# A Conv stage with four gate chunks at its end, its LayerNorm results in PSUM, and conv_out fed by pairs of tiles

## The chip, the cores and the metric

The kernel runs on one core of one Trainium2 chip. The metric is the device time of one execution in microseconds (us); smaller is better. TensorE multiplies matrices, VectorE, ScalarE and GpSimd work elementwise, and SyncE issues the DMAs. The profile names them PE, DVE, ACT, POOL and SP.

## The reference

The program is a stack of a Conformer convolution block, an HGRN2 block, and a hybrid attention layer with cross-attention and a feed-forward part, on 256 tokens of 2048 features in fp32. The change touches the first block and what feeds the second:

```python
def conformer_conv(h, w_in, dw, dw_b, ln_g, ln_b, w_out):
    u = h @ w_in
    a, b, z = jnp.split(u, 3, axis=-1)
    v = a * jax.nn.sigmoid(b)
    pad = CONV_WIDTH // 2            # CONV_WIDTH = 31
    v = lax.conv_general_dilated(v, dw[:, None, :], window_strides=(1,), padding=[(pad, pad)],
        dimension_numbers=("NWC", "WIO", "NWC"), feature_group_count=WIDTH) + dw_b
    v = jax.nn.silu(layer_norm(v, ln_g, ln_b))
    return (v * jax.nn.silu(z)) @ w_out
...
x = x + conformer_conv(rms_norm(x, conv_norm), ...)      # then hgrn2_mixer, then the second block
```

`layer_norm` takes mean and variance over all 2048 features, so its first result needs the last feature of the convolution.

## The kernel before

Activations lie feature-major: 16 tiles of 128 features on the partitions, 256 tokens in a row (`KT` = 16, `T` = 256). Weights come as a stream of 381 chunks of 1 MB, one chunk for each 128 output features with all 2048 inputs. fp32 precision is made from pieces: ScalarE rounds a chunk into its high half (`HI<-RAW`, `split_hi`, L293), VectorE or GpSimd subtracts it for the low half (`LO<-RAW,HI`, `split_lo` L300, `split_lo_pool` L307), and TensorE adds high*high, high*low and low*high. In the Conv stage that is `product3` (L324 to L326), 48 matmuls a chunk; elsewhere `product` (L315 to L318), whose high pass carries both halves of the operand `HX`.

Chunks live in a ring of four: `LO` lies in the place of `RAW`, `HI` in a ring of its own. SyncE issues the load of chunk c when chunk c-4 has been multiplied (`mm_done`). `split_hi` of chunk c waits for its load and for the same `mm_done`; `gemm` of c waits for `lo_ready` and for its PSUM bank. Results use two banks `G` in turn (`NG` = 2), so the matmuls of chunk c+2 wait until the result of c has been taken (`g_free`). Each engine runs its instructions in the order written, so whatever an engine waits for also holds what is queued behind.

**Conv stage**, chunks 0 to 47. For each feature tile ft there are three chunks, in this order: b, a, z. ScalarE takes b (`SG`, sigmoid, L603), VectorE multiplies a by it into the padded buffer `VP` (L660). ScalarE makes the first three of the 31 taps (L591), VectorE the other 28 (L645, three running sums, two of them in one PSUM bank) and joins them into `CV` (L667, L668). ScalarE squares `CV` (L583), TensorE adds up `CV` and its square over the features with a matrix of ones, two matmuls a tile (`conv_sums`, L574 and L576). ScalarE takes z (`SZ`, Silu, L616). GpSimd makes the low half of two chunks in three, VectorE that of the third, between `VP` and the taps.

**LayerNorm and handover.** After the sums of tile 15 VectorE makes mean and variance (`MU`, `VA`, L674 to L680), ScalarE the inverse root by `Ln` and `Exp` (L623, L625), and then four groups of four tiles go through: centre (L689), normalise (L693) on VectorE, Silu (L630) on ScalarE, gate with `SZ` (L697) on VectorE, high part of `HX` (L633) on ScalarE, low part (L436) on VectorE. `gemm_two` multiplies each group into chunks 48 and 49 at once as it comes.

**conv_out**, chunks 48 to 63, is a `Project`: for every chunk c it splits chunk c+2 and then adds the result of c to `X` (L523, L525), and keeps the sum of squares for the next norm. The hgrn stage starts at chunk 64. On VectorE the split of c+2 stands ahead of the eviction of c, on ScalarE ahead of the square of chunk c-1's result.

Of the kernel before, what the change touches and what calls it, by code (L numbers as in the profile page):

```python
# [21 lines left out]
P = 128  # L22
T = 256
# [50 lines left out]
H_CONV, H_CONVY, H_HG, H_HGY, H_MIX, H_MEM, H_MIXY, H_CROSS, H_CO, H_FF = [4 * n for n in range(9)] + [33]  # L74
# [121 lines left out]
def build(nc, x_in, mem_in, stream, vectors, constants, out):  # L196
    with ExitStack() as ctx:
# [42 lines left out]
        AFTER_HN = at.at  # L240
        CV = at("CV", [P, KT, T])
# [8 lines left out]
        VA = at("VA", [P, T])  # L250

# [80 lines left out]
        def gemm(pe, c, r, kt=KT, operand=None, paired=True, last_ready=None):  # L332
# [13 lines left out]
        def gemm_two(pe, c, r, h, paired=True):  # L346

            for g in range(KT // GRP):
                pe.wait_ge(h_ready, h + g + 1)
                for m in range(2):  # L350
# [3 lines left out]
                    for k in range(g * GRP, (g + 1) * GRP):  # L354
                        if paired:
                            mm = product(halves(r + m), c + m, k, HX, k, k == 0, k == KT - 1)
                        else:
                            mm = product3(gres(r + m), c + m, k, HX, k, k == 0, k == KT - 1)
                    if g == KT // GRP - 1:
# [96 lines left out]
        class Project:  # L456
# [4 lines left out]
            def __init__(self, c0, r0, n, fill, kt=KT, operand=None, ready=0, aside=(None, None, None)):  # L461
                self.aside = aside
# [6 lines left out]
            def pe(self, pe):  # L469
                if self.operand:  # L470
                    pe.wait_ge(ff_lo, self.ready - 1)

                def tiles(i, first):
                    for j in range(4):
                        if first and j < 2 and self.fill is not None:
                            if j == 0:
                                gemm_two(pe, At(self.c0), At(self.r0), self.fill)
# [16 lines left out]
            def act(self, act):  # L494
# [5 lines left out]
                def tiles(i, first=False):  # L500
                    for j in range(4):
                        if first and j == 2 and self.aside[1]:
                            self.aside[1](act)
                        split_hi(act, At(self.c0 + j + 2, 4, i))
                        if self.n and not (first and j == 0):
                            square(At(self.r0 + j - 1, 4, i), At(j - 1, 4, i))
                tiles(0, True)
                with act.Fori(1, 4 - self.ends) as i:
                    tiles(i)
                if self.ends:  # L510
                    tiles(3)
# [3 lines left out]
            def dve(self, dve):  # L515
                def tiles(i, first=False):
                    for j in range(4):
# [3 lines left out]
                        split_lo(dve, c + 2)  # L521
# [14 lines left out]
                with dve.Fori(apart, 4 - self.ends) as i:  # L536
                    tiles(i)
                if self.ends:
                    tiles(3)
# [6 lines left out]
        conv_out = Project(C_CONVO, R_CONVO, norm_hg, H_CONVY)  # L546
# [6 lines left out]

        def conv_pe(pe):
            def tiles(i, first):
                for j in range(4):
                    for m in range(3):
                        n = 3 * j + m
                        if not (first and n < 2):
                            gemm(pe, At(C_CONV + n, 12, i), At(R_CONV + n, 12, i), paired=False)  # L560
                        elif n == 0:
                            gemm_two(pe, At(C_CONV), At(R_CONV), H_CONV, False)
                    if not (first and j == 0):
                        conv_sums(pe, At(j - 1, 4, i))
            tiles(0, True)
            with pe.Fori(1, 4) as i:
                tiles(i, False)
            conv_sums(pe, At(KT - 1))
# [9 lines left out]

        def conv_act(act):
# [1744 lines left out]
```

## Time and profile before

| what | value |
|---|---|
| median of three runs | 2484.73 us (2484.51, 2484.73, 2488.1) |
| profiled execution | 2490.92 us, of which 2489.1 us is the span of the trace |
| TensorE busy | 2354.1 us (95%) |
| VectorE, ScalarE, GpSimd busy | 1611.3, 1282.4, 148.3 us |
| loads of weights | 381 of 1024 KB, all issued by SyncE |
| chain that ended last | 88% TensorE, 4% VectorE, 4% ScalarE |

The profile is one execution. The share of busy time says which engine carries the program; which wait ends last at a given place is read from the waits and the timeline. The granted clock of TensorE (1.00 is full) is listed beside the busy time of a stretch. A busy TensorE is not one at its peak.

### The profile page before, as it was taken

How to read it: one execution, taken by the hardware profiler on the slowest of the kernel's cores; microseconds unless marked ns; L12 is line 12 of the kernel's file. 1: busy time of each engine (PE TensorE's matmuls, PEld its weight loads, DVE VectorE, ACT ScalarE, POOL GpSimd, SP SyncE). 2: the span in 40 equal slices, each digit the busy share in tenths (PEclk: the TensorE clock that was granted, in tenths of full speed). 3: DMA queues.
4: the chain of work that ended last, by engine and by line, in shares of the span. 5: the costliest groups of instructions: out<-in, count | busy, mean ns of one | idle time of the engine just before them, and what ended most of it. 6: DMA issues, size and time to landing. Idle time of an engine off the chain costs nothing.

```text
span 2489.1 us, 38787 instructions
## 1 busy us (share of the span) xinstructions
PE 2354.1 (95%) x14320; PEld 2083.0 (84%) x14320; DVE 1611.3 (65%) x2314; ACT 1282.4 (52%) x1381; POOL 148.3 (6%) x36
## 2 busy tenths in 40 slices
PE   7999969899999999989899988987999999999999
PEld 6999958688888888878788866876888888888888
DVE  5878786666766676667566655664655556555566
ACT  5566553566666566445566665444443333333433
POOL 2545500000000000000000000000000000000000
PEclk8999989899999999999999988998999999999999
DMA  6444425344444443445444422541455555555556
GB/s 242 180 170 174 177 99 191 122 167 153 163 157 156 154 161 144 168 152 204 162 160 152 152 85 68 186 152 68 152 185 186 187 192 192 187 186 186 188 200 219
DMA packets 56863, 409.48 MB, mean 165 GB/s; under 512 B 6304, under 2 KB 6432, under 8 KB 7840
## 3 DMA queue, kind: packets, MB, share of 16 engines
q1 hardware_dynamic: 56736, 407.82, 45.6%
q8 instruction: 76, 1.25, 0.2%
q14 instruction: 51, 0.42, 0.1%
HBM read 405.70 MB, written 2.10 MB: 164 GB/s over the span
## 4 chain that ended last, share of the span: by engine, by line
PE 88%; DVE 4%; ACT 4%; issue 3%; DMA 1%; DVEq 0%; SPq 0%; ACTq 0%
PE G L317 23%; PE G L316 22%; PE G L315 11%; PE G L318 11%; PE G L324 4%; PE G L326 3%; PE G L325 3%; DMA RAW<-stream_dram 1%; ACT HI L293 1%; PE A L802 1%; DVE LO L300 1%; PE A L829 1%; PE A L789 1%; DVE HN L417 1%; PE A L804 0%
## 5 line engine op out<-in xcount | busy, mean ns | idle before, releaser
L293 ACT ACTIVATE HI<-RAW 128x2048 fp32r<-128x2048 f32 x381 | 728.5, 1915 | 840.4 <-DMA RAW<-stream_dram 835.7
L300 DVE TENSOR_TENSOR LO<-RAW,HI 128x2048 fp32r<-128x2048 f32 x349 | 799.4, 2291 | 349.6 <-ACT HI L293 346.6
L317 PE MATMUL G<-HX,HI 128*128 128x512 f32 x2184 | 886.1, 406 | 58.9 <-DVE HX L436 34.9
L316 PE MATMUL G<-HX,HI 128*128 128x512 f32 x2184 | 871.2, 399 | 0.0
L315 PE MATMUL G<-HX,LO 128*128 128x256 f32 x2184 | 612.9, 281 | 0.0
L318 PE MATMUL G<-HX,LO 128*128 128x256 f32 x2184 | 611.0, 280 | 0.0
L315 PEld LDWEIGHTS G<-HX,LO 128*128 128x128 f32 x2184 | 415.0, 190 | 101.3
L318 PEld LDWEIGHTS G<-HX,LO 128*128 128x128 f32 x2184 | 416.7, 191 | 92.0
L317 PEld LDWEIGHTS G<-HX,HI 128*128 128x128 f32 x2184 | 420.3, 192 | 68.7 <-DVE HX L436 38.1
L316 PEld LDWEIGHTS G<-HX,HI 128*128 128x128 f32 x2184 | 414.3, 190 | 0.0
L324 PE MATMUL G<-HX,HI 128*128 128x256 f32 x768 | 222.0, 289 | 8.9 <-DVE HX L436 7.5
L325 PE MATMUL G<-HX,HI 128*128 128x256 f32 x768 | 218.6, 285 | 0.0
L326 PE MATMUL G<-HX,LO 128*128 128x256 f32 x768 | 218.5, 285 | 0.0
L645 DVE SCALAR_TENSOR_TENSOR A<-VP,VEC,A 128x256 f32<-128x256 f32 x432 | 172.5, 484 | 4.7 <-ACT A L591 4.7
L307 POOL TENSOR_TENSOR LO<-RAW,HI 128x2048 fp32r<-128x2048 f32 x32 | 148.1, 4627 | 172.0 <-DVE LO L300 127.8
L324 PEld LDWEIGHTS G<-HX,HI 128*128 128x128 f32 x768 | 148.7, 194 | 10.2 <-DVE HX L436 7.9
L325 PEld LDWEIGHTS G<-HX,HI 128*128 128x128 f32 x768 | 148.8, 194 | 0.4
L326 PEld LDWEIGHTS G<-HX,LO 128*128 128x128 f32 x768 | 148.7, 194 | 0.0
L316 PE MATMUL G<-FX,HI 128*128 128x512 f32 x352 | 139.2, 396 | 0.0
L317 PE MATMUL G<-FX,HI 128*128 128x512 f32 x352 | 139.1, 395 | 0.0
L523 DVE TENSOR_TENSOR X<-X,G 128x256 f32 (+1 forms) x96 | 40.3, 420 | 138.9 <-PE G L316 138.9
L315 PE MATMUL G<-FX,LO 128*128 128x256 f32 x352 | 98.0, 278 | 0.0
(332 smaller groups left out, 2306.1 us busy)
## 6 DMA issues: line engine op xcount, KB each, us to landing
RAW<-stream_dram SPq DMA_DIRECT2D x381, 1024.0 KB, 4.8
X<-x_dram SPq DMA_DIRECT2D x4, 512.0 KB, 5.7
MB<-mem_dram SPq DMA_DIRECT2D x1, 2048.0 KB, 22.5
out_dram<-X SPq DMA_DIRECT2D x4, 512.0 KB, 7.9
CON<-constants_dram SPq DMA_DIRECT2D x1, 981.0 KB, 17.1
VEC<-vectors_dram SPq DMA_DIRECT2D x1, 623.5 KB, 18.3
VEC<-vectors_dram SPq DMA_DIRECT2D x1, 280.0 KB, 8.2
CON<-constants_dram SPq DMA_DIRECT2D x1, 64.5 KB, 1.9
```

What stands on the lines that cost most here:

```text
L293: nc.scalar.activation(HI[:, c.slot(RING), :], RAW[:, c.slot(RING), :], ACT.Copy).then_inc(hi_ready, 1)
L300: nc.vector.tensor_tensor(LO[:, c.slot(RING), :], RAW[:, c.slot(RING), :], HI[:, c.slot(RING), :].bitcast(F32), ALU.subtract).then_inc(lo_ ...
L307: nc.gpsimd.tensor_tensor(LO[:, c.slot(RING), :], RAW[:, c.slot(RING), :], HI[:, c.slot(RING), :].bitcast(F32), ALU.subtract).then_inc(lo_ ...
L315: nc.tensor.matmul(res[:, 1, :], wl, both[:, k, 0, :], start=False, stop=False)
L316: return nc.tensor.matmul(res, wh, both[:, k, :, :], start=False, stop=last)
L317: nc.tensor.matmul(res, wh, both[:, k, :, :], start=first, stop=False)
L318: return nc.tensor.matmul(res[:, 1, :], wl, both[:, k, 0, :], start=False, stop=last)
L324: nc.tensor.matmul(res, wh, both[:, k, 0, :], start=first, stop=False)
L325: nc.tensor.matmul(res, wh, both[:, k, 1, :], start=False, stop=False)
L326: return nc.tensor.matmul(res, wl, both[:, k, 0, :], start=False, stop=last)
L523: nc.vector.tensor_tensor(tile(X, ft), tile(X, ft), gres(r), ALU.add).then_inc(x_half, 1)
L645: return nc.vector.scalar_tensor_tensor(out, src, w, acc, ALU.mult, ALU.add)
```

## The change

1. *Order of the Conv chunks* (`conv_place`). b and a of every tile go as before, but the z chunks are numbered apart: the first twelve follow one each after the a chunk of three tiles in four, and the last four (`Z_LATE`) come after all b and a chunks, as chunks 44 to 47. The stream in DRAM keeps its order; SyncE picks the chunk by `CONV_ORDER`. The two sum matmuls of a tile stand in the middle of a later chunk (`within`), and the stage is written out without loops.
2. *Splits.* GpSimd makes the low half of chunks 2 to 50, VectorE none of them.
3. *LayerNorm.* ScalarE takes `Sqrt` with its table loaded ahead, VectorE a `reciprocal`. The mean, the inverse root and the results of Silu lie in PSUM (`MUP`, `RRP`, `gated_tile`), so each VectorE operation there has one input in PSUM.
4. *Handover.* Pairs of tiles (`TWOS`) instead of groups of four, into an operand of its own, `HXB`, at the end of SBUF. The halves of chunks 48 to 50 and the last three gates are placed between the pairs.
5. *conv_out* splits three chunks ahead (`ahead=3`) instead of two.
6. *Memory input* `MB` (2 MB) is loaded in four pieces between the loads of chunks 67 and 80, not at the start.

```diff
+def conv_place(ft, m):
+    q, j = divmod(ft, 4)
+    if m < 2:
+        return 11 * q + (0, 2, 5, 8)[j] + m
+    if ft >= KT - Z_LATE:
+        return 3 * KT - KT + ft
+    q, j = divmod(ft, 3)
+    return 11 * q + (4, 7, 10)[j]
...
+CONV_ORDER = {conv_place(ft, m): 3 * ft + m for ft in range(KT) for m in range(3)}
...
+                if within and k == within[0]:
+                    within[1](pe)
...
-        conv_out = Project(C_CONVO, R_CONVO, norm_hg, H_CONVY)
+        conv_out = Project(C_CONVO, R_CONVO, norm_hg, H_CONVY, operand=HXB, ahead=3)
...
+            for ft in range(KT):
+                if ft:
+                    project(ft, 0, sums(ft - 2))
+                    project(ft, 1)
+                else:
+                    gemm_two(pe, conv_chunk(0, 0), conv_result(0, 0), H_CONV, False)
+                if z_after(ft) is not None:
+                    project(z_after(ft), 2)
+            for n, z in enumerate(range(KT - Z_LATE, KT)):
+                project(z, 2, sums(KT - 2 + n) if n < 2 else None)
...
+            split_hi(act, conv_chunk(KT - 4, 2) + 3)
+            gate(KT - 4)
             square(At(KT - 1))
+            act.preload_act_table_set("sqrt_and_others")
             act.wait_ge(cv_mu, 4)
-            nc.scalar.activation(LR[:], VA[:], ACT.Ln, bias=EPSC).then_inc(cv_ln, 1)
-            act.wait_ge(cv_ln, 1)
-            nc.scalar.activation(RR[:], LR[:], ACT.Exp, scale=-0.5).then_inc(cv_rr, 1)
+            nc.scalar.activation(LR[:], VA[:], ACT.Sqrt, bias=EPSC).then_inc(cv_ln, 1)
+            split_hi(act, At(C_CONVO))
+            gate(KT - 3)
...
+            activate(0)
+            for g in range(len(TWOS)):
+                if g + 1 < len(TWOS):
+                    activate(g + 1)
+                if g == 1:
+                    split_hi(act, At(C_CONVO + 1))
+                if g == 3:
+                    gate(KT - 2)
+                if g == 4:
+                    split_hi(act, At(C_CONVO + 2))
+                if g == 5:
+                    gate(KT - 1)
+                high(g)
...
-                    wait(dve, lo_ready, c + 3)
-                    split_lo(dve, c + 3)
...
+            nc.vector.tensor_copy(MUP, MU[:]).then_inc(cv_mu, 1)
+            dve.wait_ge(cv_mu, 5)
+            step("c0")
+            dve.wait_ge(cv_ln, 1)
+            nc.vector.reciprocal(RRP, LR[:]).then_inc(cv_rr, 1)
...
-            with pool.Fori(0, 4) as i:
-                for j in range(4):
-                    split_lo_pool(pool, At(C_CONV + 3 * j + 2, 12, i))
-                    split_lo_pool(pool, At(C_CONV + 3 * j + 4, 12, i))
+            for p in range(2, C_CONVO + 3):
+                split_lo_pool(pool, At(p))
...
-            sp.dma_start(MB[:], mem_in).then_inc(s_mem, 16)
...
+            first = C_CONVO + KT + RING
+            loads(C_CONVO, first)
+            for g in range(KT // GRP):
+                sp.dma_start(MB[:, g * GRP:(g + 1) * GRP, :], mem_in[:, g * GRP:(g + 1) * GRP, :]).then_inc(s_mem, 16)
+                loads(first + g * RING, first + (g + 1) * RING)
```

Three places in the engines' order. First VectorE at the start of a tile, before (in its loop; the names with `ISA` and `REGISTER_ALU` are register work):

```order
L170 ISA [waits g_free0]
L660 TENSOR_TENSOR VP<-G,SG 128x256 [waits mm_done]
L170 REGISTER_ALU
L170 REGISTER_ALU [waits lo_ready]
L300 TENSOR_TENSOR LO<-RAW,HI 128x2048 [waits hi_ready]
L170 ISA
L645 ISA [waits cv_tap0]
L645 SCALAR_TENSOR_TENSOR A<-VP,VEC,A 128x256
```

and VectorE for the second tile of the changed kernel:

```order
L744 TENSOR_TENSOR VP<-G,SG 128x256 [waits mm_done,g_free0]
L728 SCALAR_TENSOR_TENSOR A<-VP,VEC,A 128x256 [waits cv_tap0]
L728 SCALAR_TENSOR_TENSOR A<-VP,VEC,A 128x256 x2
L728 SCALAR_TENSOR_TENSOR A<-VP,VEC,A 128x256 [waits cv_tap] x23
L728 SCALAR_TENSOR_TENSOR CA<-VP,VEC,A 128x256 [waits cv_tap]
```

The split between the multiplication and the taps is gone; `cv_tap0` is the wait for ScalarE's three taps.

Second ScalarE from the last square to the first wide copy, before:

```order
L583 ACTIVATE SC<-CV 128x256 [waits cv_sums,cv_done]
L623 ACT_TABLE_LOAD
L623 ACTIVATE LR<-VA,CON 128x256 [waits cv_mu]
L625 ACT_TABLE_LOAD
L625 ACTIVATE RR<-LR 128x256 [waits cv_ln]
L630 ACT_TABLE_LOAD
L630 ACTIVATE CV<-CV,VEC 128x256 [waits cv_t] x4
L633 ACTIVATE HX<-CV 128x4x256 [waits cv_pad]
```

and in the changed kernel, up to the split of chunk 49 (`raw_ready1`; the one of chunk 48 waits `raw_ready0`):

```order
L686 ACTIVATE LR<-VA,CON 128x256 [waits cv_mu]
L322 ACTIVATE HI<-RAW 128x2048 [waits mm_done,raw_ready0]
L661 ACT_TABLE_LOAD
L661 ACTIVATE SZ<-G 128x256 [waits mm_done]
L696 ACTIVATE A<-CV,VEC 128x256 [waits cv_t]
L696 ACTIVATE A<-CV,VEC 128x256
L696 ACTIVATE A<-CV,VEC 128x256 [waits cv_t]
L696 ACTIVATE A<-CV,VEC 128x256
L702 ACTIVATE HXB<-A 128x2x256 [waits cv_pad]
L696 ACTIVATE A<-CV,VEC 128x256 [waits cv_t]
L696 ACTIVATE A<-CV,VEC 128x256
L322 ACTIVATE HI<-RAW 128x2048 [waits mm_done,raw_ready1]
```

Splits and a gate now stand inside the chain; chunk 49's stands behind three pairs of Silu.

Third ScalarE at the start of conv_out. Before (chunk 50 is `raw_ready2`):

```order
L293 ACTIVATE HI<-RAW 128x2048 [waits mm_done,raw_ready2]
L293 ACTIVATE HI<-RAW 128x2048 [waits mm_done,raw_ready3]
L498 ACTIVATE SQ<-X 128x256 [waits n_ss,g_free0]
L293 ACTIVATE HI<-RAW 128x2048 [waits mm_done,raw_ready0]
L498 ACTIVATE SQ<-X 128x256 [waits n_ss,g_free1]
```

and now:

```order
L322 ACTIVATE HI<-RAW 128x2048 [waits mm_done,raw_ready3]
L322 ACTIVATE HI<-RAW 128x2048 [waits mm_done,raw_ready0]
L530 ACTIVATE SQ<-X 128x256 [waits n_ss,g_free0]
L322 ACTIVATE HI<-RAW 128x2048 [waits mm_done,raw_ready1]
L530 ACTIVATE SQ<-X 128x256 [waits n_ss,g_free1]
```

The same pattern, one chunk deeper: the first split here is that of chunk 51, and the square of chunk 48's result stands behind the split of chunk 52.

## Rows read from the trace of the kernel before

**Rows 1.** Busy time by stretch: stretch, its length, busy us (count), clock, DMA share, GB/s.

```profile
75.00:328.00 253.00, 244.84 (x1998) 243.00 (x1996) 202.96 (x449) 146.85 (x179) 124.93 (x27) 0.99 0.47 173
...
328.00:348.00 20.00, 8.54 (x32) 6.58 (x33) 16.52 (x18) 13.33 (x20) 0.00 (x0) 0.59 0.00 1
```

**Rows 2.** TensorE's waits, 319 to 365 us: total us, times, longest.

```profile
PE G L317 <- DVE HX L436: 14.2, 4, 11.2
PE A L574 <- DVE CV L668: 8.2, 1, 8.2
```

**Rows 3.** Timeline of VectorE, last two tiles and LayerNorm: start, duration, instruction, idle before.

```profile
295.13 0.43 DVE L660 TENSOR_TENSOR VP<-G,SG 128x256 f32<-128x256 f32 x1 [3.46 <-PE G L326]
...
313.25 0.42 DVE L660 TENSOR_TENSOR VP<-G,SG 128x256 f32<-128x256 f32 x1 [3.50 <-PE G L326]
...
315.83 10.39 DVE L645 SCALAR_TENSOR_TENSOR A<-VP,VEC,A 128x256 f32<-128x256 f32 x26
...
327.60 0.42 DVE L668 TENSOR_TENSOR CV<-A,CA 128x256 f32 x1
330.19 0.42 DVE L674 TENSOR_SCALAR MU<-A 128x256 f32<-128x256 f32 x1 [2.17 <-PE A L576]
...
331.78 1.22 DVE L689 TENSOR_TENSOR CV<-CV,MU 128x1024 f32<-128x1024 f32 x1
```

**Rows 4.** Timeline of TensorE: the sums of one tile.

```profile
318.81 0.59 PE L574 MATMUL A<-CV,CON 128*128 x2
319.24 0.59 PE L576 MATMUL A<-SC,CON 128*128 128x256 f32 x2
```

**Rows 5.** Timeline of VectorE in conv_out: a split, and evictions of chunks 51 to 53.

```profile
358.49 2.29 DVE L300 TENSOR_TENSOR LO<-RAW,HI 128x2048 fp32r<-128x2048 f32 x1
...
370.14 0.42 DVE L523 TENSOR_TENSOR X<-X,G 128x256 f32<-128x256 f32 x1 [0.53 <-PE G L316]
...
375.82 0.42 DVE L523 TENSOR_TENSOR X<-X,G 128x256 f32 x1 [1.88 <-PE G L316]
...
381.39 0.42 DVE L523 TENSOR_TENSOR X<-X,G 128x256 f32 x1 [1.98 <-PE G L316]
```

**Rows 6.** Timeline of VectorE at the start: tile 0 and the multiplication of tile 1.

```profile
41.68 0.42 DVE L660 TENSOR_TENSOR VP<-G,SG 128x256 f32<-128x256 f32 x1 [5.58 <-PE G L326]
...
48.56 10.28 DVE L645 SCALAR_TENSOR_TENSOR A<-VP,VEC,A 128x256 f32<-128x256 f32 x26 [4.26 <-ACT A L591]
...
60.57 0.42 DVE L660 TENSOR_TENSOR VP<-G,SG 128x256 f32<-128x256 f32 x1
```

**Rows 7.** Timeline of GpSimd: a pair of splits and the last one.

```profile
63.26 9.39 POOL L307 TENSOR_TENSOR LO<-RAW,HI 128x2048 fp32r<-128x2048 f32 x2 [6.56 <-DVE LO L300]
...
315.96 4.59 POOL L307 TENSOR_TENSOR LO<-RAW,HI 128x2048 fp32r<-128x2048 f32 x1 [8.74 <-DVE LO L300]
```

**Rows 8.** The tile `RAW`, 350 to 560 us: 32 loads.

```profile
DMA to landing us min/median/max: 4.6/4.8/7.6
```

**Rows 9.** Timeline of ScalarE: tables, Silu, wide copy, two splits in conv_out.

```profile
332.43 1.28 ACT L625 ACT_TABLE_LOAD   x1
333.72 0.42 ACT L625 ACTIVATE RR<-LR 128x256 f32<-128x256 f32 x1
...
335.45 2.08 ACT L630 ACTIVATE CV<-CV,VEC 128x256 f32<-128x256 f32 x4
338.96 1.06 ACT L633 ACTIVATE HX<-CV 128x1024 fp32r<-128x1024 f32 x1 [1.43 <-DVE CV L697]
...
375.17 1.92 ACT L293 ACTIVATE HI<-RAW 128x2048 fp32r<-128x2048 f32 x1 [3.25 <-DMA RAW<-stream_dram]
...
397.57 1.92 ACT L293 ACTIVATE HI<-RAW 128x2048 fp32r<-128x2048 f32 x1 [3.50 <-DMA RAW<-stream_dram]
```

**Rows 10.** The lines with a reciprocal: duration ns min/median/max, first and last start, shape.

```profile
L1506 DVE RECIPROCAL RC<-SL x8: 191/192/194, 1243.1 to 1435.4; 128x6 f32<-128x6 f32 x8
...
L2011 DVE RECIPROCAL RX<-SX x4: 157/162/167, 1685.9 to 1697.4; 128x2 f32<-128x2 f32 x4
```

More of the change, by code:

```diff
@@ L240, in build @@
         AFTER_HN = at.at
+        at = Layout(WORK)
         CV = at("CV", [P, KT, T])
@@ L344, in gemm, with gemm_two @@
             mm.then_inc(mm_done, 1)
-        def gemm_two(pe, c, r, h, paired=True):
-            for g in range(KT // GRP):
+        def gemm_two(pe, c, r, h, paired=True, operand=None):
+            both = HX if operand is None else operand
+            for g, (k0, k1) in enumerate(FILL[h]):
                 pe.wait_ge(h_ready, h + g + 1)
@@ L469, in pe @@
             def pe(self, pe):
-                if self.operand:
+                if self.ready:
                     pe.wait_ge(ff_lo, self.ready - 1)
@@ L515, in dve, with tiles @@
             def dve(self, dve):
-                def tiles(i, first=False):
+                def tiles(i, first=False, last=False):
                     for j in range(4):
@@ L520, in tiles @@
                         c, r, ft = At(self.c0 + j, 4, i), At(self.r0 + j, 4, i), At(j, 4, i)
-                        split_lo(dve, c + 2)
+                        if first and j == 0 and self.ahead > 2:
+                            wait(dve, lo_ready, c + self.ahead)
+                        if not (last and j + self.ahead > 5):
+                            split_lo(dve, c + self.ahead)
                         wait(dve, mm_done, c + 1)
@@ L535, in dve @@
                     tiles(0, True)
-                with dve.Fori(apart, 4 - self.ends) as i:
+                behind = int(self.ends or self.ahead > 2)
+                with dve.Fori(apart, 4 - behind) as i:
                     tiles(i)
-                if self.ends:
-                    tiles(3)
+                if behind:
+                    tiles(3, last=True)
         cv_tap, cv_done, cv_sq, cv_sums, cv_ln, cv_rr, cv_mu, cv_t, cv_act, cv_hh, cv_pad, cv_tap0, cv_dw = (
@@ L617, in conv_act, with gate @@
-            tiles(0, True)
-            with act.Fori(1, 3) as i:
-                tiles(i, False)
-            tiles(3, False, True)
+            def gate(z):
+                wait(act, mm_done, conv_chunk(z, 2) + 1)
+                r = conv_result(z, 2)
+                nc.scalar.activation(SZ[:, z, :], gres(r), ACT.Silu).then_inc(g_free[r.slot(NG)], 1)
+            for ft in range(KT):
+                c, r = conv_chunk(ft, 0), conv_result(ft, 0)
+                split_hi(act, c + 3)
+                wait(act, cv_tap0, ft - 1)
+                wait(act, mm_done, c + 1)
+                if ft >= 2:
+                    taken(act, conv_result(ft - 2, 1))
+                nc.scalar.activation(SG[:, ft % 2, :], gres(r), ACT.Sigmoid).then_inc(g_free[r.slot(NG)], 1)
+                first = V_AT["dw"] + ft * TAPS
+                nc.scalar.activation(DW[:, ft % 2, 0:SUMS], VEC[:, first:first + SUMS], ACT.Copy)
+                nc.scalar.activation(DW[:, ft % 2, SUMS:], vec("dw_b", ft), ACT.Copy).then_inc(cv_dw, 1)
+                split_hi(act, c + 4)
+                first_taps(ft)
+                if ft:
+                    square(At(ft - 1))
+                if z_after(ft) is not None:
+                    split_hi(act, c + 5)
+                    gate(z_after(ft))
```

240 lines of the change are left out of this document (131 added, 109 removed).

## The prediction

> **What bounds the kernel now.** I read the busy time by stretch first [rows 1]. From 75 to 328 us TensorE is busy 244.8 of 253 us at granted clock 0.99; from 328 to 348 it is busy 8.5 of 20 us, at 0.59. So the Conv stage is bound by TensorE until its last feature tile, and then something else bounds it. TensorE's waits from 319 to 365 us say what [rows 2]: 8.2 us for the last convolution tile `CV`, 14.2 us in four waits for `HX`, the operand of conv_out. Together 22.4 us, all at one place: the handover from the convolution through LayerNorm to conv_out. Everything later (the hgrn stage onward) is untouched by the change except for when it starts.
>
> Next the pieces of that handover, as clock times in the profiled execution. The last a chunk ends where the multiplication of tile 15 starts, 313.25; the one before started at 295.13, so a feature tile takes 18.12 us [rows 3]. Of these the two sum matmuls cost 0.86 (318.81 to 319.24 is one of them) [rows 4], and each chunk (18.12 - 0.86) / 3 = 5.75 us. VectorE then sums the taps and is done with `CV` at 328.02, 14.8 after the chunk's end; the statistics take 330.19 to 331.78; and chunk 51, the fourth of conv_out, has ended at 370.14 [rows 3, 5]. I measure both kernels from the end of the last a chunk ("0") to the end of chunk 51: before it is 370.1 - 313.2 = 56.9 us, with chunk 47 (the last z) in it. From there conv_out runs at 5.57 us a chunk (375.82 to 381.39) [rows 5].
>
> **The change, part by part.**
>
> *Four z chunks behind the last a chunk.* The last a chunk was number 46 and is now number 42. It comes 4 x 5.75 = 23.0 us earlier, and the four chunks fill the handover. That is the whole gain; the rest is what the new order gives back.
>
> *The start of the stage.* The first two a chunks are now 2 chunks apart instead of 3. VectorE's taps of tile 0 start at 48.56, held by ScalarE's first taps, and it multiplies tile 1 at 60.57 [rows 6]. Nothing in the change moves these: the wait is for ScalarE, which splits chunk 4 first. Chunk 5 is now the one that needs the PSUM bank of that multiplication. Chunk 1 ends at 41.68 [rows 6], so chunk 4 would end at 41.7 + 3 x 5.75 = 59.0, and the bank is free at 61.0: **2.0 us lost**. In the later groups the same short spacing costs nothing. There the taps start 2.6 us after their a chunk [rows 3] (against 6.9 at the start), so a tile takes VectorE 14.8 us; the second a chunk follows 2 x 5.75 + 0.86 = 12.4 us after the first, its multiplication comes 2.6 late, and the bank is wanted 5.75 later. Over four tiles TensorE needs 11 x 5.75 + 4 x 0.86 = 66.7 us and VectorE 59.2.
>
> *All splits on GpSimd.* 49 splits instead of 32. Two in a row take 9.39, one 4.59, all beside VectorE's taps [rows 7]: 4.7 us against a chunk of 5.75, nothing on the path. The order of a chunk's preparation is load (4.8 us median) [rows 8], ScalarE's half (1.92) [rows 9], GpSimd's half (4.7): 11.5 of the 17.25 us that three chunks give. VectorE loses 16 splits of 2.29, which hid its wait for ScalarE's first taps; that wait stands bare now, so the tile ends at the same 14.8.
>
> *The handover.* With 0 at the last a chunk's end. Chunk 43 ends at 5.75, chunk 44, with the sums of tile 14 in it, at 12.4. Chunk 45 carries the last sums in its middle, at 15.2; `CV` is ready at 14.8 and its square by 15.3, the sums at 16.1, so chunk 45 ends at 19.0, 46 at 24.7, 47 at **30.5**. Statistics: 1.6 (330.19 to 331.78) [rows 3], so 17.8 with the hops. Copy of the mean into PSUM 18.1, centring of four tiles 1.2, to 19.3 [rows 3]. Sqrt meanwhile, its table loaded ahead. The reciprocal is the only operation on this chain whose length I have to build: 6 columns took 192 ns and 2 columns 162 [rows 10], 7.5 ns a column, so 256 columns are 2.07 us (bounds: 0.42, as any plain operation of 256 columns, and 2.1). To 21.4. Two small normalisations of 0.6, centring, normalisation: 25.0. ScalarE: half of chunk 48 from 18.4 to 20.3, Silu's table (1.28) and a gate to 22.0, first Silu pair (1.0; four took 2.08) 23.1 and the second 24.1, first wide copy after VectorE's gating at 25.5 to 26.1 (half of 1.06) [rows 9]. Then it does the third Silu pair (27.1) and only then the split of chunk 49, to 29.0. GpSimd adds 4.7: **chunk 49 is whole at 33.7**. This is what comes last. TensorE starts chunk 48 at 30.5, does one pair of tiles (0.7) and waits 2.5 us for chunk 49. From there it is the bound: eight pairs at 1.39 (an eighth of 2 x 5.57), ending at 44.2, while the last pair is handed over at 41.8.
>
> *conv_out prepared three chunks ahead.* ScalarE splits chunk 51 at 41.1 to 43.0, VectorE to 45.3, and the eviction of chunk 48 stands behind that on VectorE: chunk 50 starts at 46.2, not 44.2. The load of chunk 52 leaves when chunk 48 is done (43.5), lands at 48.4, is split by 52.5, and the eviction of chunk 49 behind it ends at 53.4, where chunk 51 wanted to start at 51.8. Chunk 51 ends at 53.4 + 5.6 = **59.0**, against 56.9: 2.1 given back. In the steady run ScalarE starts the split of a chunk 375.17, 0.65 before the end of a chunk [rows 5, 9]; one chunk deeper, VectorE has split by 3.6 us after the end of the chunk that it must evict, and has evicted it (two additions of 0.42) by 4.5, where 5.57 is the limit. So nothing is lost there, with 1.1 us to spare.
>
> *Memory load.* Its 2 MB leave the start of the program and go in four pieces between loads 67 and 80. At the start they hid nothing and hide nothing now. In the hgrn stage a piece beside a load makes that load later by some 2.4 us (half of 4.8) [rows 8]. A load has 17.25 us for its 4.8 + 1.92 + 2.29 there; I take zero, and 0 to 2 as bounds.
>
> *Port of VectorE and GpSimd.* No row of this trace has a VectorE operation with both inputs in SBUF beside a GpSimd split; the taps (one input in PSUM) ran beside one: 26 of them took 10.39 us, 0.40 each, with a split beside the first 4.6 us [rows 3, 7]. Now one such operation, the square of the mean (0.42), meets GpSimd's split of chunk 47 (12.6 to 17.3). The Trainium skill, page "SBUF — State Buffer", section "SBUF: two separate sides", says that the pair of ports which VectorE and GpSimd share is an exclusive lock, and that a VectorE operation with two SBUF inputs waits until a GpSimd operation that reads SBUF ends. By that rule the square starts at 17.3 instead of 16.6, and chunk 49 comes 0.7 later. The operations that the change puts in PSUM would be free of it.
>
> *Table loads.* Silu's load takes 1.28 us, and the next activation starts 1.29 after it (332.43 and the next at 333.72) [rows 9]. The Trainium skill, page "ScalarE: Activation LUTs", section "What ACT_TABLE_LOAD costs", adds a drain of 1.38 to each switch. With it chunk 49 would be 1.4 later and the gain 17.5; the rows show no such drain, so it is not in the sum.
>
> **The sum.** 23.0 - 2.0 - 2.1 = 18.9 us. The profiled execution took 2490.92 us with a span of 2489.1, 6.2 above the median of the three runs (2484.73); the difference is taken off both alike. Against the median: 2484.7 - 18.9 = **2465.8 us**.
>
> **Rivals.**
> 1. *A clean handover.* ScalarE's and VectorE's chains are shorter than I hop through them (the reciprocal 0.42), so chunk 49 is there in time and no eviction is late. From 0 to the end of chunk 51 TensorE has 9 chunks and two pairs of sums, 5 x 5.75 + 4 x 5.57 + 1.7 = 52.8. Gain 23.0 + 4.1 - 2.0 = 25: 2460. Against it: the eviction behind the deeper split does not depend on the reciprocal.
> 2. *A slow handover.* Each of the 8 pairs crosses ScalarE and VectorE twice, and the pair is at their mercy if the operations on PSUM, at this size on no row, or the port cost half as much again: the ~1.7 us a pair becomes 2.5, the last pair is handed over at 48 instead of 42, and the split of chunk 49 slides too. 6 to 9 us less: gain 10 to 13, 2472 to 2475.
> 3. *conv_out's evictions become the bound.* Each waits behind a split for a load that leaves late. Spare is 1.1 us on a landing of 4.8. The slowest landing here was 7.6 [rows 8]; at that, 1.7 us a chunk for 12 chunks is 20 us, and the time is 2486, as before. For it: the spare is thin. Against it: five of ScalarE's splits in a row started 5.6 apart (375.17 to 397.57) [rows 9], so the loads of the steady run land evenly.
> 4. *GpSimd becomes the bound: slower.* If its split, next to VectorE's operations, takes more than a chunk, every one of 46 chunks pays the excess. It decides from 5.75 us a split. The gain is gone at 5.75 + 18.9/46 = 6.2, and at 6.4 the time is 2496. Against it: 4.7 beside the taps [rows 7].
> 5. *The chunks are moved and nothing is gained*, since the load or split chain of the z chunks at the end sets the pace anyway. that TensorE idles 8.2 us in all from 75 to 328, all of it for the last `CV` [rows 1, 2], speaks against it; I give it no chance of its own apart from 3.
>
> **How the numbers follow.** Forecast (gain 14 to 24, 2461 to 2471): 0.66. Rival 1: 0.07. Rival 2: 0.14. Rival 3: 0.07. Rival 4: 0.06. The range takes the forecast, rival 1's time and rival 2 (with 1 us of scatter each side, the three runs before being 3.6 apart): 2459 to 2477, holding 0.87 of the cases, of which some falls to sizes I missed. Faster by over 0.2% (5 us, about what a measurement of this kernel can tell from no change): 0.66 + 0.07 + 0.14 = 0.87. Same 0.07. Slower 0.06.
>
> **What would show it.** In the trace after: the multiplication of tile 15 some 21 us earlier (292 us); one wait of about 2 us of TensorE before chunk 5; no wait of 8 us for `CV`, and waits for `HXB` near zero; a wait of 2 to 3 us for `LO` on chunk 49; about 2 and 1.6 us of waits for evictions at chunks 50 and 51; the reciprocal at 2.07 us; granted clock near 1 through the handover; GpSimd's splits at 4.7; hgrn's stage unchanged in length. The forecast is wrong if chunks in the body take more than 5.75 us, if GpSimd's splits stretch, or if conv_out's chunks take more than 5.57.

## The result, and the profile after

| | before | changed |
|---|---|---|
| median, runs of one chip | 2486.42 us (15 runs, 2484.46 to 2492.02) | 2483.21 us (15 runs, 2478.3 to 2487.76) |
| profiled execution | 2490.92 us (span 2489.1) | 2483.07 us (span 2481.3) |
| ratio | | 0.998, 95% interval 0.9973 to 0.9988 |

The change makes the kernel 3.2 us faster, not 18.9: below the low end of the forecast gain, and outside the range (2459 to 2477). A second comparison on another chip gave 2483.54 against 2488.83, ratio 0.9977 (0.9967 to 0.9986), 5.3 us. The prediction took 5 us as what can be told from no change: the first result lies under that mark, the second just over it.

TensorE's waits in the changed kernel, first from 20 to 120 us and then from 280 to 375 us (total us, times, longest):

```profile
PE G L353 <- DVE HX L468: 7.5, 1, 7.5
PE G L353 <- DVE VP L744: 1.4, 1, 1.4
PE G L353 <- DVE LO L329: 1.1, 1, 1.1
```

```profile
PE G L346 <- ACT SZ L661: 6.4, 2, 4.1
PE G L346 <- DVE X L562: 3.6, 2, 3.2
```

The 8.2 us for `CV` and the 14.2 us for `HX` of [rows 2] are gone, and no wait for `HXB` has come. In the place of the second stands a wait that the prediction does not have: 6.4 us for `SZ`. TensorE reads no `SZ`; the wait is for the PSUM bank `G`, which ScalarE frees when it has taken a gate chunk out of it. ScalarE's timeline shows where those two gates stand:

```profile
315.73 0.60 ACT L702 ACTIVATE HXB<-A 128x512 fp32r<-128x512 f32 x1 [1.55 <-DVE A L776]
316.22 1.05 ACT L696 ACTIVATE A<-CV,VEC 128x256 f32<-128x256 f32 x2
317.20 1.90 ACT L322 ACTIVATE HI<-RAW 128x2048 fp32r<-128x2048 f32 x1
...
321.47 1.06 ACT L696 ACTIVATE A<-CV,VEC 128x256 f32<-128x256 f32 x2 [0.42 <-DVE CV L770]
322.47 0.36 ACT L661 ACTIVATE SZ<-G 128x256 f32<-128x256 f32 x1
...
324.20 1.90 ACT L322 ACTIVATE HI<-RAW 128x2048 fp32r<-128x2048 f32 x1
326.00 0.58 ACT L702 ACTIVATE HXB<-A 128x512 fp32r<-128x512 f32 x1
326.48 1.05 ACT L696 ACTIVATE A<-CV,VEC 128x256 f32<-128x256 f32 x2
327.46 0.37 ACT L661 ACTIVATE SZ<-G 128x256 f32<-128x256 f32 x1
...
344.76 1.92 ACT L322 ACTIVATE HI<-RAW 128x2048 fp32r<-128x2048 f32 x1 [12.25 <-DMA RAW<-stream_dram]
```

Chunk 46 (gate 14) has ended by about 315 (the end of chunk 47, 320.6, less one chunk), but its gate comes at 322.47, behind the splits of chunks 48 and 49 and five pairs of Silu. TensorE's next rows show that chunk 47 ends at 320.6 and chunk 48 waits 2.37 for that bank. Chunk 49 then waits 4.06 for the gate of 327.46.

```profile
320.33 0.28 PE L355 MATMUL G<-HX,LO 128*128 128x256 f32 x1
322.98 0.47 PE L346 MATMUL G<-HXB,HI 128*128 128x512 f32 x1 [2.37 <-ACT SZ L661]
```

The last row of ScalarE above is the consequence: `gemm_two` interleaves chunks 48 and 49, so chunk 48 is done only at 339.8, and only then may the load of chunk 52 leave. Its split follows at 344.76, and on VectorE the eviction of chunk 49 stands behind that split:

```profile
339.82 0.42 DVE L560 TENSOR_TENSOR X<-X,G 128x256 f32<-128x256 f32 x1 [4.88 <-PE G L345]
340.28 0.42 DVE L562 TENSOR_TENSOR X<-X,G 128x256 f32<-128x256 f32 x1
346.71 2.29 DVE L329 TENSOR_TENSOR LO<-RAW,HI 128x2048 fp32r<-128x2048 f32 x1 [6.01 <-ACT HI L322]
348.92 0.41 DVE L560 TENSOR_TENSOR X<-X,G 128x256 f32<-128x256 f32 x1
...
358.50 0.42 DVE L560 TENSOR_TENSOR X<-X,G 128x256 f32<-128x256 f32 x1 [2.46 <-PE G L345]
```

The row at 358.50 is the end of chunk 51. Busy time by stretch (columns as in [rows 1]):

```profile
75.00:283.00 208.00, 208.00 (x1696) 206.58 (x1695) 155.69 (x393) 120.08 (x148) 159.22 (x35) 1.00 0.48 174
300.00:320.00 20.00, 20.00 (x165) 19.68 (x164) 17.59 (x30) 14.21 (x19) 11.47 (x4) 1.00 0.45 159
...
325.00:345.00 20.00, 16.66 (x84) 14.28 (x85) 9.06 (x12) 7.41 (x12) 4.55 (x1) 0.83 0.19 73
345.00:360.00 15.00, 11.79 (x52) 9.86 (x51) 10.14 (x12) 6.53 (x6) 0.00 (x0) 0.77 0.33 117
```

The body has no gap. Behind the waits the granted clock falls, to means of 0.83 and 0.77.

**From the trace to the medians.** From the last a chunk's end, which is 23.2 us earlier than before (290.02 against 313.25), to the end of chunk 51 it is now 68.5 us, against 56.9. That leaves 23.2 - 11.6 = 11.6 us. Of these, 1.6 are there before the first multiplication of the stage (40.10 against 41.68). That moment lies anywhere from 40.07 to 41.91 in the traces of the experiments, so it is no gain of the change; from the multiplication of tile 0 to that of tile 15 the change saves 21.7 us (249.92 against 271.57). At the last eviction of conv_out the changed kernel is 11.4 ahead (425.70 against 437.12), at the end of the program 7.8; the 3.6 us go in stages that the change does not touch. From that eviction to the end before took 2052.0 us and the changed kernel 2055.6, but the kernels of the experiments, which are the same there, took 2050.5 (x7) to 2057.4 (z0). The medians differ by 3.2 and 5.3, less still: the profiled execution of before lies 4.5 us above its median, that of the changed kernel at its median.

### The profile page after: what moved, and what is told of

It is laid out like the page before. It is cut to its first block, busy times and chain, and to the rows that moved or that the text cites. A ratio compares the mean times of both kernels' runs of the same rounds, so it can differ in the third digit from the quotient of the medians.

```text
span 2481.3 us, 37445 instructions
## 1 busy us (share of the span) xinstructions
PE 2355.5 (95%) x14320; PEld 2084.3 (84%) x14320; DVE 1575.3 (63%) x2308; ACT 1269.2 (51%) x1375; POOL 226.5 (9%) x53
## 4 chain that ended last, share of the span: by engine, by line
PE 85%; DVE 5%; ACT 5%; issue 3%; DMA 2%; DVEq 0%; SPq 0%; ACTq 0%
PE G L346 22%; PE G L345 22%; PE G L344 11%; PE G L347 11%; PE G L353 3%; PE G L354 3%; PE G L355 3%; DMA RAW<-stream_dram 2%; ACT HI L322 1%; PE A L903 1%; DVE LO L329 1%; PE A L890 1%; PE A L930 1%; DVE HN L449 1%; DVE A L728 0%
## 5 line engine op out<-in xcount | busy, mean ns | idle before, releaser
L329 DVE TENSOR_TENSOR LO<-RAW,HI 128x2048 fp32r<-128x2048 f32 x332 | 760.4, 2291 | 378.9 <-ACT HI L322 376.8
L346 PE MATMUL G<-HX,HI 128*128 128x512 f32 x2056 | 835.3, 406 | 45.7 <-DVE HX L468 21.4
L345 PE MATMUL G<-HX,HI 128*128 128x512 f32 x2056 | 820.5, 399 | 0.0
L344 PE MATMUL G<-HX,LO 128*128 128x256 f32 x2056 | 577.2, 281 | 0.0
L347 PE MATMUL G<-HX,LO 128*128 128x256 f32 x2056 | 575.9, 280 | 0.0
L344 PEld LDWEIGHTS G<-HX,LO 128*128 128x128 f32 x2056 | 391.3, 190 | 95.6
L347 PEld LDWEIGHTS G<-HX,LO 128*128 128x128 f32 x2056 | 392.5, 191 | 86.8
L346 PEld LDWEIGHTS G<-HX,HI 128*128 128x128 f32 x2056 | 395.9, 193 | 53.6 <-DVE HX L468 22.9
L345 PEld LDWEIGHTS G<-HX,HI 128*128 128x128 f32 x2056 | 390.2, 190 | 0.0
L336 POOL TENSOR_TENSOR LO<-RAW,HI 128x2048 fp32r<-128x2048 f32 x49 | 226.3, 4618 | 104.0 <-ACT HI L322 103.3
L355 PE MATMUL G<-HX,LO 128*128 128x256 f32 x768 | 218.3, 284 | 0.0
L353 PEld LDWEIGHTS G<-HX,HI 128*128 128x128 f32 x768 | 148.5, 193 | 11.7 <-DVE HX L468 7.9
L354 PEld LDWEIGHTS G<-HX,HI 128*128 128x128 f32 x768 | 148.5, 193 | 0.4
L355 PEld LDWEIGHTS G<-HX,LO 128*128 128x128 f32 x768 | 148.5, 193 | 0.0
```

Source lines behind the costliest of these rows:

```text
L329: nc.vector.tensor_tensor(LO[:, c.slot(RING), :], RAW[:, c.slot(RING), :], HI[:, c.slot(RING), :].bitcast(F32), ALU.subtract).then_inc(lo_ ...
L336: nc.gpsimd.tensor_tensor(LO[:, c.slot(RING), :], RAW[:, c.slot(RING), :], HI[:, c.slot(RING), :].bitcast(F32), ALU.subtract).then_inc(lo_ ...
L344: nc.tensor.matmul(res[:, 1, :], wl, both[:, k, 0, :], start=False, stop=False)
L345: return nc.tensor.matmul(res, wh, both[:, k, :, :], start=False, stop=last)
L346: nc.tensor.matmul(res, wh, both[:, k, :, :], start=first, stop=False)
L347: return nc.tensor.matmul(res[:, 1, :], wl, both[:, k, 0, :], start=False, stop=last)
```

## The experiments

The theory from this trace: the loss sits between chunks 47 and 51, and each wait of TensorE there comes from in-order work that stands ahead of the instruction that frees its bank. The rival: the late chunks bring little anyway, since the LayerNorm chain or the deeper preparation bounds the handover. The runs below are in three groups, each on one chip, with before at 2489.39, 2488.83 and 2488.61 us. "Gain" is the median of before less that of the kernel.

**x1_gates, x2_evict, x3_both, b1_mb_late.** x1 takes the last two gates earlier on ScalarE:

```diff
                 if g == 1:
+                    gate(KT - 2)
                     split_hi(act, At(C_CONVO + 1))
                 if g == 3:
-                    gate(KT - 2)
+                    gate(KT - 1)
...
-                if g == 5:
-                    gate(KT - 1)
```

> The changed kernel with only the last two Silu gates moved earlier on ScalarE: z of tile 14 ahead of the split of chunk 49, z of tile 15 after the fourth pair instead of the sixth. Theory A: conv_out's first two chunks wait 2.4 and 4.1 us for these gates to free their PSUM banks; then chunk 48 starts when the z chunks end, chunk 49 waits only for its low half (about 2.6 us), the two waits of 6.4 us become about 2.6, and the time falls by 4 us against the changed kernel (up to 7 if TensorE's clock stays up). Rival B (what is gained at the handover is lost again later, since the part after conv_out was 3.6 us longer in the profile): the wait goes but the time falls by less than 1 us.

x2 puts the eviction of chunk c ahead of the split of c+3 on VectorE:

```diff
-                        if not (last and j + self.ahead > 5):
+                        if self.ahead == 2:
                             split_lo(dve, c + self.ahead)
...
+                        if self.ahead > 2 and not (last and j + self.ahead > 5):
+                            split_lo(dve, c + self.ahead)
```

> The changed kernel with conv_out's eviction of chunk c ahead of the split of chunk c+3 on VectorE, gates as they were. Theory A: the wait of 3.2 us for the eviction of chunk 49, which stands behind a split whose load leaves late, goes, and with it the fall of the clock after it (chunk 51 took 8.5 us for 5.6): 3 to 6 us faster than the changed kernel. Rival B: under 1 us. Rival C (the load itself is late, so the wait only moves from the eviction to the low half of chunk 52): the wait is named LO instead and the time falls by 0 to 2 us.

x3 is both.

> Both edits together. Theory A: 7 to 11 us faster than the changed kernel, some 10 to 14 faster than the kernel before. Rival B: within 2 us of the changed kernel.

b1 is the kernel before with the memory input in four pieces between loads 67 and 80, as the change has it.

```diff
-            sp.dma_start(MB[:], mem_in).then_inc(s_mem, 16)
...
+            loads(RING, first)
+            for g in range(KT // GRP):
+                sp.dma_start(MB[:, g * GRP:(g + 1) * GRP, :], mem_in[:, g * GRP:(g + 1) * GRP, :]).then_inc(s_mem, 16)
+                loads(first + g * RING, first + (g + 1) * RING)
```

> The kernel before with one part of the change alone: the 2 MB of memory input loaded in four pieces between the loads of chunks 67 and 80 instead of at the start. My prediction priced it at 0 to 2 us; theory A: within 1 us of the kernel before. Rival D (these pieces delay ScalarE's splits at the start of the hgrn stage, which would explain that this part grew): 2 to 4 us slower than the kernel before, with the stretch from the end of conv_out to the end of the span 2 to 4 us longer.

Measured: x1 2478.06 us, ratio 0.9956 (0.9944 to 0.9968), gain 11.3. x2 2476.16, 0.9947 (0.9934 to 0.996), gain 13.2. x3 2473.56, 0.9938 (0.9925 to 0.9951), gain 15.8. b1 2487.75, 0.9994 (0.9985 to 1.0003): the memory load costs and brings nothing that can be told, and from conv_out's last eviction to the end it took 2052.5 us, as before (2052.0), so rival D did not come. TensorE's waits in the handover, of x1 and then of x2 and x3:

```profile
PE G L346 <- DVE X L562: 3.6, 2, 2.6
PE G L346 <- POOL LO L336: 2.6, 1, 2.6
```

```profile
PE G L346 <- ACT SZ L663: 6.6, 2, 4.1
PE G L346 <- DVE X L562: 0.5, 1, 0.5
```

```profile
PE G L346 <- POOL LO L336: 3.0, 1, 3.0
PE G L346 <- DVE X L562: 0.5, 1, 0.5
```

Each edit takes away the wait that it aims at, and the other stays. The two are not additive (11.3 and 13.2 apart, 15.8 together, over 3.2 to 5.3 for the changed kernel). Over the changed kernel x1 brings 6 to 8 us and x2 8 to 10, where 4 (up to 7) and 3 to 6 were expected; x3 brings 10 to 13, where 7 to 11 were. With the gates gone, what the prediction had as the last event comes to light: a wait of 2.6 to 3.0 us for chunk 49's low half on GpSimd.

Part of what an edit brings is TensorE's clock. Busy time by stretch of x1 (columns as in [rows 1]):

```profile
320.00:340.00 20.00, 16.82 (x108) 14.81 (x107) 17.25 (x24) 16.05 (x25) 9.22 (x2) 1.00 0.32 110
340.00:360.00 20.00, 17.02 (x96) 14.66 (x97) 10.27 (x13) 6.94 (x7) 0.00 (x0) 1.00 0.53 207
```

The granted clock stays at 1.00 although TensorE waits 2.6, 1.0 and 2.6 us there. From 320 to 340 us it is 0.74 in x2, behind waits of 2.6 and 4.1, and 0.91 in x3, behind one of 3.0.

**a0_changed, x4_split49, x5_taps0, p1_stats_sbuf.** a0 is the changed kernel again.

> The changed kernel once more, so that it is timed on the same chip as the next three. 3 to 5 us faster than the kernel before. Its two waits for the gates (2.4 and 4.1 us) and the one for the eviction of chunk 49 (3.2 us) are there again if they belong to the order and not to that one execution.

x4 is x3 with the high half of chunk 49 ahead of the first wide copy:

```diff
+                if g == 0:
+                    split_hi(act, At(C_CONVO + 1))
                 if g == 1:
                     gate(KT - 2)
-                    split_hi(act, At(C_CONVO + 1))
```

> Gates early and evictions first, and ScalarE's split of chunk 49 one pair earlier, right behind the second Silu pair, where it idled 1.6 us. Theory A (after the gates, the low half of chunk 49 is what comes last, 3.0 us in the trace with both edits): that wait falls to 0 to 0.5 us and the time lies 12 to 14 us under the changed kernel. If it moves on to a wait for HXB instead, 10 to 11.

x5 is x4 with tile 0's first taps ahead of the split of chunk 4:

```diff
+                if ft == 0:
+                    first_taps(ft)
                 split_hi(act, c + 4)
-                first_taps(ft)
+                if ft:
+                    first_taps(ft)
```

> The same, and for tile 0 alone ScalarE's first taps ahead of its split of chunk 4, whose load it waits for. Theory A: VectorE starts the taps of tile 0 some 4 us earlier, TensorE's wait of 1.4 to 2.4 us for the multiplication of tile 1 (chunk 5) is gone, and the time is 1.5 to 2 us under the one without this edit. Rival: the wait moves to a low half of chunk 4 or 5, and nothing is gained.

p1 is x4 with the mean and the inverse root in SBUF, as the kernel before has them:

```diff
-        MUP, RRP = A[4][:, T:2 * T], A[4][:, 0:T]
+        MUP, RRP = MU[:], RR[:]
...
-            nc.vector.tensor_copy(MUP, MU[:]).then_inc(cv_mu, 1)
-            dve.wait_ge(cv_mu, 5)
```

> The kernel with gates, evictions and split moved, and one part of the change undone: mean and inverse root stay in SBUF (MU, RR), the copy of the mean into PSUM is gone. Centring and normalising then read two SBUF operands while GpSimd splits chunks 48 and 49. Theory P (a shared port holds such an operation until the split ends; the square of the mean took 0.62 to 0.88 us beside a split and 0.42 alone): the first two normalisations and the next centring end only with the split of chunk 48, 3 to 4 us later than before, the first gating follows, conv_out is handed its pairs later, and the time is 1 to 4 us above that of the same kernel with PSUM. Rival Q (no such hold, or the cover of the z chunks is deep enough): within 0.5 us of it.

Measured: a0 2483.54 us, 0.9977 (0.9967 to 0.9986), with 6.7 us for `SZ` and 3.6 for `X` again. x4 2470.11, 0.9921 (0.9907 to 0.9934), gain 18.7, 13.4 under a0 as expected: the wait for chunk 49's half is gone. x5 2466.54, 0.9906 (0.9891 to 0.9922), gain 22.3: its trace has no wait for `VP` at the start. The 3.6 us over x4, where 1.5 to 2 were expected, are the 1.9 us that x4 waited there and the clock behind that wait: from 60 to 65 us it was 0.66 in x4 and 1.00 in x5. From the multiplication of tile 0 to that of tile 3 x4 took 51.33 us and x5 47.77. p1 2477.35, 0.9948 (0.9934 to 0.9961): 7.2 us slower than x4, where 1 to 4 were expected. VectorE's timeline of x4 and then of p1, and GpSimd's of p1:

```profile
315.00 1.28 DVE L772 TENSOR_TENSOR CV<-CV,A 128x512 f32<-128x512 f32 x2
316.20 1.21 DVE L768 TENSOR_TENSOR CV<-CV,A 128x1024 f32<-128x1024 f32 x1
```

```profile
314.48 5.36 DVE L772 TENSOR_TENSOR CV<-CV,RR 128x512 f32<-128x512 f32 x2
319.76 1.21 DVE L768 TENSOR_TENSOR CV<-CV,MU 128x1024 f32<-128x1024 f32 x1
...
324.27 4.59 DVE L768 TENSOR_TENSOR CV<-CV,MU 128x1024 f32<-128x1024 f32 x1
```

```profile
314.07 4.61 POOL L336 TENSOR_TENSOR LO<-RAW,HI 128x2048 fp32r<-128x2048 f32 x1 [4.06 <-ACT HI L322]
323.23 4.55 POOL L336 TENSOR_TENSOR LO<-RAW,HI 128x2048 fp32r<-128x2048 f32 x1 [4.55 <-ACT HI L322]
```

With one input in PSUM, a pair of normalisations takes 1.28 us beside a split; with both in SBUF it takes 5.36 and ends at 319.8, where GpSimd's split (314.07 to 318.68) has ended. Between the two splits the same kind of operation takes 1.21. VectorE stands still while GpSimd works, and the whole chain of pairs slides with it, to a wait of 6.8 us for the gate behind it. This is what the Trainium skill, page "SBUF — State Buffer", section "SBUF: two separate sides", describes as an exclusive lock of the pair of ports that the two engines share, and the trace agrees. Behind TensorE's wait the granted clock is 0.51 from 330 to 335 us, so the 7.2 us are the hold with what followed from it.

**x6_gate15, x7_ahead2, z0_no_late.** x6 is x5 with the last gate ahead of pair 4's Silu:

```diff
+                if g == 3:
+                    gate(KT - 1)
...
-                if g == 3:
-                    gate(KT - 1)
```

> As x5_taps0, with ScalarE's gate of chunk z15 moved once more, ahead of the activation of chunk 4 (it stood behind it). In x5_taps0 TensorE still waited 1.1 us for that gate (ScalarE line of the gate, PSUM bank of chunk 49). Theory (each wait of TensorE in the handover comes from in-order work that stands ahead of the instruction that frees its bank): that wait goes, the time is about 1 us under x5_taps0, some 23 us under the kernel before. Rival (TensorE then waits for something else, the low half of chunk 49 or 50, at the same moment): same time as x5_taps0 within 0.5 us, with the wait under another name.

x7 is x6 with conv_out two chunks ahead, as before, so that VectorE splits chunk 50:

```diff
-        conv_out = Project(C_CONVO, R_CONVO, norm_hg, H_CONVY, operand=HXB, ahead=3)
+        conv_out = Project(C_CONVO, R_CONVO, norm_hg, H_CONVY, operand=HXB, ahead=2)
...
-                if g == 4:
-                    split_hi(act, At(C_CONVO + 2))
...
-            for p in range(2, C_CONVO + 3):
+            for p in range(2, C_CONVO + 2):
```

> As x6_gate15, but chunk 50's split is left to Project's own order, with VectorE, two chunks ahead instead of three; GpSimd splits up to chunk 49 only. Theory (in the handover TensorE is bound by who releases it last, and a split that comes two chunks ahead stands behind evictions and statistics on VectorE): a wait of TensorE for chunk 50's low half of 2 to 3 us, so 2 to 3 us slower than x6_gate15. Rival (GpSimd is the late one, its split of 50 comes last): 1 us or more faster than x6_gate15.

z0 is x6 with the chunks in the order of before:

```diff
-    if ft >= KT - Z_LATE:
-        return 3 * KT - KT + ft
-    q, j = divmod(ft, 3)
-    return 11 * q + (4, 7, 10)[j]
+    return 3 * ft + m
```

> As x6_gate15, but the four gate chunks are not moved to the stage's end (order of the kernel before), and the sums of a tile's halves are as there; all mends of the handover stay. Theory (TensorE needs the four late chunks, 22 to 23 us of work, as cover for the LayerNorm): it stands idle about 21 us again behind the last chunk of the values, the pairs reach conv_out some 7 us sooner, and the time is about 16 us over x6_gate15, near 2482. Rival (the mends alone made the gain, and the late chunks only move the idle time): less than 5 us slower than x6_gate15.

Measured: x6 2466.46 us, ratio 0.991 (0.9896 to 0.9923), gain 22.2. The wait for the gate is gone, but 0.5 us for `HXB` has come in its place, and the time is that of x5: the theory's 1 us did not show. The rival was right on the time, though the wait that came is for `HXB` and not for a low half. x7 2466.56, 0.9908 (0.9893 to 0.9923), the same as x6. z0 2490.01, 1.0001 (0.9992 to 1.001): no gain left. z0 has no late gates, and ScalarE's halves of chunks 48 to 50 come before the LayerNorm there, so none of them stands between the pairs. TensorE's waits of x7 and z0 in the handover:

```profile
PE G L346 <- DVE X L562: 2.0, 1, 2.0
PE A L627 <- DVE CV L753: 1.1, 1, 1.1
PE G L346 <- DVE HXB L784: 0.3, 1, 0.3
```

```profile
PE G L340 <- DVE HXB L765: 12.0, 3, 10.7
PE A L618 <- DVE CV L734: 8.0, 1, 8.0
PE G L340 <- DVE X L556: 0.5, 1, 0.5
```

In x7 the expected wait for the low half did not come; there are 2.0 us for an eviction instead, and conv_out's last eviction is at 413.08, against 409.98 in x6. That would be the 2 to 3 us, but in these two executions x7 has 2.4 of them back between 1455 and 1555 us, in a stage that is the same in both, where its clock was 0.97 against 0.91 from 1500 to 1560. So the timing cannot tell depth 2 from depth 3. Nor does x7 change the depth alone: with `ahead=2` the split stands ahead of the eviction again, as in the kernel before, which undoes x2's edit. Its VectorE splits chunk 50 at 331.07 and evicts chunk 48 only at 333.28. The low half was whole at 333.36, and TensorE had waited since 332.3, so some 1.1 of the 2.0 us would have stood under the name of the low half (an estimate from these rows).

z0 shows what the four late chunks are worth: 23.5 us, all of their 23.0, not the 16 that I expected. From the multiplication of tile 0 to that of tile 15 z0 takes 271.13 us and x6 248.25, 22.9 less. VectorE has the low part of the first pair ready at 339.05 in z0 and at 315.55 in x6, 27.2 us after the last a chunk's end in both:

```profile
311.88 0.43 DVE L728 TENSOR_TENSOR VP<-G,SG 128x256 f32<-128x256 f32 x1 [4.04 <-PE G L349]
...
338.36 0.69 DVE L765 TENSOR_TENSOR HXB<-A,HXB 128x512 fp32r<-128x512 f32 x1
```

```profile
288.32 0.43 DVE L749 TENSOR_TENSOR VP<-G,SG 128x256 f32<-128x256 f32 x1 [3.98 <-PE G L355]
...
314.86 0.69 DVE L786 TENSOR_TENSOR HXB<-A,HXB 128x512 fp32r<-128x512 f32 x1 [0.24 <-ACT HXB L707]
```

I had thought that the gates and splits between the pairs make the chain 7 us longer. They do not: they stand where ScalarE would wait for VectorE (in z0 it does so for 2.17, 1.55 and 1.12 us there). In z0 TensorE starts the pairs 3 us sooner than in x6 (27.2 against 30.2), but after 10.7 us of waiting, at half clock:

```profile
318.00:339.00 21.00, 2.45 (x8) 1.34 (x6) 18.49 (x36) 9.32 (x14) 4.51 (x1) 0.61 0.13 50
339.00:343.00 4.00, 3.89 (x12) 3.41 (x13) 4.00 (x6) 2.79 (x6) 0.00 (x0) 0.50 0.00 0
```

Both reach the end of chunk 52 alike, 60.3 us (z0, 372.13 - 311.88, one row of its timeline not shown) and 60.2 us (x6, 348.50 - 288.32) after that chunk. Over the same stretch before took 62.6 us (375.82 - 313.25), so the rest of the change shortens it by 2.3 us in z0's trace; the medians show none of it. The mends bring nothing that the medians can tell without the late chunks, and the late chunks little without the mends.

## Why the prediction was wrong

- **Four chunks behind the last a chunk: 23.0 us.** Right in size: z0 against x6 is 23.5, and the multiplications of tiles 0 and 15 are 21.7 us closer than before, which is 23.0 less the wait of 1.4 at the start. That the last a chunk came at 290.02, where 292 was forecast, is for the most part the start of this execution, 1.6 us earlier.
- **The start, 2.0 us lost.** Right as a wait: 1.4 us here, 1.6, 1.9 and 2.4 in a0, x4 and x1. The clock behind it is missing in the prediction: 1.00 here, but 0.66 for 5 us in x4, and undoing the wait brought 3.6.
- **All splits on GpSimd, no cost.** Right: 208.00 of 208 us busy in the body; its splits took 4.6 us. Rival 4 did not come.
- **The handover: this is the step that failed.** It said that chunk 49's low half "is what comes last", after TensorE "starts chunk 48 at 30.5". Chunk 47 did end at 30.6 (320.6) and the half was whole at 33.7 (323.75, by its split's start at 319.18 and length of 4.57), as forecast. But chunk 48 needs the bank of gate 14 and chunk 49 that of gate 15, and I followed the gates through the order of instructions as work of ScalarE only, never as what frees a bank. The rule was at hand (chunk c+2 waits until the result of c has been taken); I did not apply it to chunks 46 to 49. Instead of 2.5 us for `LO` TensorE waited 6.4 for `SZ`. x1, where both gates come in time, has the waits that the prediction added up: 2.6 for `LO` and 3.6 for `X`.
- **What the gates do not explain.** x1 gains 11.3 us, so the gates are worth 6 to 8 and the forecast of 18.9 still misses by 7.6. From the multiplication of tile 0 to the end of chunk 51 x1's trace is 16.0 us shorter than before's: the multiplications of tiles 0 and 15 are 19.5 closer, where 21.0 was forecast, and from 0 to the end of chunk 51 there are 60.4 us (chunk 51 taken as 5.57 from its start at 348.82), where 59.0 was. The other 4.7 us lie between the traces and the medians, where every kernel with the change in it loses something, 0.2 us (x2) to 6.9 (the changed kernel itself).
- **The evictions, 3.6 us (2.0 and 1.6).** Their sum was right, 3.6 (0.4 and 3.2), by luck. The split of chunk 51 did not hold the first: it was done at 334.94, and chunk 48 ended at 339.8. The second is twice its forecast because the split that it stands behind is late, as chunk 48 is.
- **TensorE's clock.** The forecast had it near 1. From 0 to the end of chunk 51 there are 30.6 us up to chunk 47, four chunks of 5.57 and the waits of 10.0, together 62.9; measured 68.5. The 5.6 us left lie where the clock was 0.83 and 0.77; x4, x5 and x6, whose waits there sum to 1.8 us or less, show 1.00. So does x1 with waits of 6.2 us, so the sum of the waits alone does not settle it. Of the 9.5 us by which 68.5 exceeds the forecast 59.0, 3.9 are longer waits and the rest goes with the clock.
- **Sizes.** The reciprocal took 1.75 us, not 2.07. The square of the mean took 0.62 in the trace after, 0.84 in x6 and 0.42 in p1, where no split stood beside it (the one from 305.44 ended at 310.02, the square began at 310.43): the lock, at 0.2 and 0.4 us, where the prediction estimated 0.7. Silu's table load took 1.28 with the next activation 1.30 after it (310.48 and 311.78; the row at 332.43 in [rows 9] is the load for `Exp`, not for Silu), so the drain of 1.38 us of the prediction's second page (the Trainium skill, "ScalarE: Activation LUTs", section "What ACT_TABLE_LOAD costs") does not show here. MB costs nothing (b1). conv_out's evictions kept to 5.6 us a chunk, so rival 3 was not it.
- **Which rival.** Rival 2 (a slow handover, gain 10 to 13) has the size that the trace shows, 11.6, but another mechanism, and the medians gave less than its lower end. Of the 8.2 us between 11.4 in the trace and 3.2 in the medians, 4.5 are the distance of before's profiled execution from its median and 3.6 go in the later stages; for these no one place was found. They are less than the 6.9 us by which the later stages differ between x7 and z0, and their cause stays open. Rival 1 (a clean handover, gain 25) is what x6 comes near: 25.7 us from the multiplication of tile 0 to the end of chunk 52 in its trace, 22.2 in the medians.

x4 has the two mends of the gates and evictions, the earlier split and the early stall: its gain of 18.7 is what the forecast gave to the change. That is chance. Its wait for an eviction is 0.5 us where the forecast had 3.6, it waits 1.3 for a gate and not for `LO`, and it loses 3.6 at the start where the forecast had 2.0.

## What to carry to other kernels

When work is moved to cover a gap, list for every buffer and bank in the gap the one instruction that frees it, and read on that engine what stands ahead of it; a step that nobody waits for as data can still hold the bank of the next one. Move the freeing instructions to the front of a crowded stretch, and evictions ahead of splits that wait for a load. Price a short wait of TensorE as a range, from its length to about twice it, for the clock may go down behind it: x4's wait of 1.9 us cost 3.6, x1's two waits of 2.6 us in the handover left the clock at 1.00.

## What the runs showed of the hardware

- VectorE on two SBUF inputs beside a GpSimd operation took 5.36 us where it took 1.28 with one input in PSUM, and 4.59 where it took 1.21; for the kernel that was 7.2 us, the waits and the lower clock behind it included.
- Behind waits of 2.4 and 4.1 us the granted clock had a mean of 0.83 (325 to 345 us), and behind two more, of 0.4 and 3.2, of 0.77 (345 to 360). In x6, with two waits of 0.5, it stayed at 1.00, and in x1 too (320 to 360 us), with waits of 2.6, 1.0 and 2.6. In x4 one wait of 1.9 us, behind a stretch from 50 us on that was busy at 1.00, was followed by 0.66 from 60 to 65 us, and in x1 one of 2.4 likewise.
- The same stage of the same code ran at granted clock 0.91 in one execution and at 0.97 in another, worth some 2.4 us: as much as what one edit here could bring.
